# Second norms by chunk, the routing chain first in line, and the shared expert moved into the expert loop

### What does this kernel compute?

```python
    for l in range(DEPTH):                       # 2 layers
        ...                                      # norm, mixer
        xc = (xc + mc[:, None, 2] * oc).astype(x_prompt.dtype)
        xl = (xl + ml[:, None, 2] * ol).astype(x_sample.dtype)
        hc2 = modulate(rms_norm(xc, norm2_g[l]), mc[:, None, 3], mc[:, None, 4]).astype(xc.dtype)
        hl2 = modulate(rms_norm(xl, norm2_g[l]), ml[:, None, 3], ml[:, None, 4]).astype(xl.dtype)
        tok = jnp.concatenate([hc2.reshape(-1, D_MODEL), hl2.reshape(-1, D_MODEL)], axis=0)
        f = moe(tok, router_w[l], router_bias[l], exp_w_gate[l], exp_w_up[l], exp_w_down[l],
                sh_w_gate[l], sh_w_up[l], sh_w_down[l])
        ...                                      # x += gate * f

def moe(x, router_w, router_bias, w_gate, w_up, w_down, s_gate, s_up, s_down):
    scores = jax.nn.sigmoid((x @ router_w).astype(jnp.float32))       # 64 experts
    ...                                                               # best 4 of 8 groups, then best 6
    wts = wts / (jnp.sum(wts, axis=-1, keepdims=True) + 1e-20) * ROUTED_SCALE
    return routed_experts(x, idx, wts, w_gate, w_up, w_down) + swiglu(x, s_gate, s_up, s_down)

def swiglu(x, wg, wu, wd):
    return (jax.nn.silu(x @ wg) * (x @ wu)) @ wd                      # 1024 -> 256 -> 1024
```

### Which lines change?

- The second norm of each layer goes by the eight chunks of the features: each chunk is squared as soon as its part of the output projection is added, six squares are summed on VectorE, and the sum over partitions takes three products. Scaling and shifting are by chunk too, on VectorE and ScalarE, and the barrier behind the output projection is gone.
- The router computes the logits turned, 64 experts by 384 tokens, chunk by chunk; they are turned back behind the exponential. The products and steps that lead to the experts' order follow with no other products among them but the turning of the tokens' rows.
- The slots of tokens in the fixed units are computed from the routing mask directly (`f_pos`, `f_tab`), without the experts' order.
- The shared expert's three pieces are loaded ahead of units 22, 24 and 26, and its products are done at the ends of units 22 to 28, in one bank.

```diff
+SHARED_STEPS = {22: ["gate0"], 23: ["gate1"], 24: ["up0"], 25: ["up1"], 26: ["down00", "down01"], 27: ["down10", "down11"],
+                28: ["down20", "down21"]}
+SHARED_PIECES = (22, 24, 26)
+SHARED_DELAY = (6, 6, 10)
+SHARED_ENDS = (2, 4, 10)
...
-    return fixed + [p for p in order if UNITS[p[1]][p[2]] >= FIXED]
+    order = fixed + [p for p in order if UNITS[p[1]][p[2]] >= FIXED]
+    for k, u in enumerate(SHARED_PIECES):
+        order.insert(order.index(("gate", u, 0)), ("shared", k, 0))
+    return order
...
-        at["shared", l] = len(pieces)
-        add([w["sh_w_gate"][l].rearrange("(p c) n -> p c n", c=J), w["sh_w_up"][l].rearrange("(p c) n -> p c n", c=J)])
-        add([w["sh_w_down"][l].rearrange("(p c) n -> p c n", c=2)])
         at["experts", l] = len(pieces)
-        pieces += [None] * (3 * EXPERTS)
-        group += [group[-1]] * (3 * EXPERTS)
+        pieces += [None] * NPIECES
+        group += [group[-1]] * NPIECES
...
-                if n == q + 2 * RING + RING - 2:
-                    order = order[:2] + list(late) + order[2:]
-                    first_use.update({n + 2 + i: ("late", l) for i in range(LATE)})
-                if n == loops[0] + 3 * EXPERTS:
+                if n == q + 2 * RING + 4:
+                    order = list(late) + order
+                    first_use.update({n + i: ("late", l) for i in range(LATE)})
+                if n == loops[0] + NPIECES:
                     order = [i for i in order if i < RING]
+                order += [i for when, i in held_back if when == n]
                 at_slot[n] = order.pop(0)
-                order.append(at_slot[n])
+                i = n - loops[l]
+                if 0 <= i < NPIECES and PIECES[i][0] == "shared":
+                    held_back.append((n + SHARED_DELAY[PIECES[i][1]], at_slot[n]))
+                else:
+                    order.append(at_slot[n])
...
-                    sp.wait_ge(sem("one_hot_ready"), NU * l + 1)
+                    sp.wait_ge(sem("routing_steps"), 5 * (l + 1))
...
+                    if kind == "shared":
+                        sp.wait_ge(sem("shared_ready"), 10 * l + SHARED_ENDS[u])
+                        return
...
+                if kind == "shared":
+                    src = (w["sh_w_gate"], w["sh_w_up"], w["sh_w_down"])[u][l].rearrange("(p c) n -> p c n", c=2 if u == 2 else J)
+                    sp.dma_start(slot(n).rearrange("p (c k) -> p c k", c=2 if u == 2 else J), src)\
+                        .then_inc(sem("ring_loaded", slot_of[n]), 16)
+                    continue
...
+        OUT_BANKS = (0, 2, 3, 4, 5, 6, 7, 0)
...
+            def norm_of_chunks(l):
+
+                pe.wait_ge(sem("x_ready"), 9 * l + 7)
+                nc.tensor.matmul(bank[1][:, 0:NTOK], C["ones"], squares[:, 0, :], True, False)
+                for c in (6, 7):
+                    pe.wait_ge(sem("squares_ready"), h_before(2 * l + 2) + c + 1)
+                    last = nc.tensor.matmul(bank[1][:, 0:NTOK], C["ones"], squares[:, c, :], False, c == 7)
+                last.then_inc(sem("sumsq_ready"), 1)
...
+                    if j == J - 1:
+                        pe.wait_ge(sem("x_ready"), 9 * l + 1)
...
-                end_phase()
 
             def router(l):
-                pe.wait_ge(sem("h_ready"), 2 * l + 2)
                 pe.wait_ge(sem("parts_loaded"), 64 * l + 64)
-                for t in range(TILES):
-                    for c in range(J):
-                        last = nc.tensor.matmul(bank[2][:, 64 * t:64 * t + 64], hT[:, c, t * P:(t + 1) * P], m_router[:, c, :], c == 0,
-                                  c == J - 1)
+                for c in range(J):
+                    if c < 6:
+                        pe.wait_ge(sem("h_ready"), 7 * l + 2 + c)
+                    else:
+                        pe.wait_ge(sem("scaled_ready"), 7 * (l + 1))
+                    last = nc.tensor.matmul(bank[3][0:EXPERTS, 0:NTOK], m_router[:, c, :], hT[:, c, :], c == 0, c == J - 1)
                 last.then_inc(sem("logits_ready"), 1)
 
-                for k in range(6):
+                def turn_rows(k):
                     t, half = divmod(k, 2)
                     for i in range(4):
                         last = nc.tensor.transpose(bank[row_banks[k]][:, i * P:(i + 1) * P],
                                                    hT[:, 4 * half + i, t * P:(t + 1) * P], C["ident"])
                     last.then_inc(sem("rows_ready"), 1)
 
-                n = at["shared", l]
-                gate, up, dn = rows(n, J, FF), rows(n + 1, J, FF), rows(n + 2, 2, D)
-
-                def product(w_, b, half, chunks):
-
-                    for c in chunks:
-                        last = nc.tensor.matmul(bank[b][:, 0:NTOK], w_[:, c, half::2], hT[:, c, :], c == 0, c == J - 1)
-                    return last
-
-                def shared_down(t):
-
-                    for half in range(2):
-                        for c in range(2):
-                            last = nc.tensor.matmul(bank[shared_banks[t][half]][:, :], x_h[c][:, t * P:(t + 1) * P],
-                                      dn[:, c, half * 512:(half + 1) * 512], c == 0, c == 1)
-                    last.then_inc(sem("shared_ready"), 1)
-
-                loaded(n)
-                loaded(n + 1)
-                pe.wait_ge(sem("rows_saved"), 6 * l + 4)
-                product(gate, 6, 0, range(J))
-                product(up, 7, 0, range(J)).then_inc(sem("gu_ready"), 1)
-                product(gate, 4, 1, range(J))
-
-                pe.wait_ge(sem("routing_steps"), 4 * l + 1)
+                turn_rows(0)
+                pe.wait_ge(sem("logit_exps"), l + 1)
+                for t in range(TILES):
+                    last = nc.tensor.transpose(bank[2][:, 64 * t:64 * t + 64], m_wt[0:EXPERTS, t * P:(t + 1) * P],
+                                               C["ident"][0:EXPERTS, 0:EXPERTS])
+                last.then_inc(sem("logits_ready"), 1)
+                for k in range(1, 6):
+                    turn_rows(k)
+
+                pe.wait_ge(sem("routing_steps"), 5 * l + 1)
                 for t in range(TILES):
                     nc.tensor.matmul(bank[2][:, 192:256], C["ones"], m_t0[:, t, :], t == 0, t == 2)
                 for t in range(TILES):
                     last = nc.tensor.matmul(bank[2][0:EXPERTS, 448:449], m_t0[:, t, :], one_col, t == 0, t == 2)
                 last.then_inc(sem("routing_products"), 1)
-                product(up, 5, 1, range(0, 4))
-                pe.wait_ge(sem("routing_steps"), 4 * l + 2)
+                for t in range(TILES):
+                    o = FIXED * t
+                    for s in range(t):
+                        nc.tensor.matmul(f_before[:, o:o + FIXED], C["ones"], m_t0[:, s, 0:FIXED], s == 0, False)
+                    last = nc.tensor.matmul(f_before[:, o:o + FIXED], C["strict0"], m_t0[:, t, 0:FIXED], t == 0, True)
+                last.then_inc(sem("routing_products"), 1)
+                pe.wait_ge(sem("routing_steps"), 5 * l + 2)
                 for t in range(TILES):
                     last = nc.tensor.transpose(bank[3][0:EXPERTS, t * P:(t + 1) * P], m_w[:, t, :], C["ident"])
                 last.then_inc(sem("routingT_ready"), 1)
-                product(up, 5, 1, range(4, J)).then_inc(sem("gu_ready"), 1)
-                pe.drain().then_inc(sem("ring_released"), 1)
 
                 pe.wait_ge(sem("rows_saved"), 6 * (l + 1))
-                pe.wait_ge(sem("routing_steps"), 4 * l + 3)
+                picks(l, 0)
+                pe.wait_ge(sem("routing_steps"), 5 * l + 3)
                 nc.tensor.matmul(bank[0][0:1, 0:64], token_col[0:EXPERTS, :], m_pick, True, True)
                 last = nc.tensor.matmul(bank[0][0:1, 64:128], m_count_col, m_pick, True, True)
                 last.then_inc(sem("routing_products"), 1)
@@ -1192,26 +1222,39 @@
                               True)
                 last.then_inc(sem("routing_products"), 1)
                 nc.tensor.matmul(bank[3][0:EXPERTS, 0:NTOK], m_pick, m_wt[0:EXPERTS, :], True, True).then_inc(sem("routingT_ready"), 1)
-
-                pe.wait_ge(sem("routing_steps"), 4 * l + 4)
+                picks(l, 1)
+
+                pe.wait_ge(sem("routing_steps"), 5 * l + 4)
                 for t in range(TILES):
                     for s in range(t):
                         nc.tensor.matmul(bank[1][:, 64 * t:64 * t + 64], C["ones"], m_eq[:, s, :], s == 0, False)
                     last = nc.tensor.matmul(bank[1][:, 64 * t:64 * t + 64], C["strict0"], m_eq[:, t, :], t == 0, True)
                 last.then_inc(sem("routing_products"), 1)
-
-                loaded(n + 2)
-                pe.wait_ge(sem("hid_ready"), gates_before(l) - 1)
-                picks(l, 0)
-                pe.wait_ge(sem("hid_ready"), gates_before(l))
-                shared_down(0)
-                picks(l, 1)
-                shared_down(1)
                 picks(l, 2)
```

(184 more changed lines are left out.)

61 lines of the change are left out of this document (29 added, 32 removed).

### What did one profiled run look like?

The page is one execution under the profiler, slowest core; times in us unless marked ns, Lnnn a source line. Parts: engine busy times, 40 slices in busy tenths (PEclk is TensorE's granted clock), DMA queues, the critical chain, the costliest instruction groups (busy, mean ns, idle before and its releaser), DMA issues.

```text
span 2465.7 us, 36143 instructions
## 1 busy us (share of the span) xinstructions
PE 1922.5 (78%) x15073; PEld 1276.9 (52%) x15073; DVE 766.2 (31%) x1608; ACT 351.6 (14%) x797; POOL 307.5 (12%) x354
## 2 busy tenths in 40 slices
PE   4997799998889778687707998677878979668772
PEld 2445577787566444454403445566766645335441
DVE  1144455662411111111033465565342111111104
ACT  1003322310111011010100124111111101001000
POOL 0000234430011010011000000232001111001000
PEclk8997899988799898898857998788888999889886
DMA  7642232315259999999860122000225999999984
GB/s 297 220 185 62 87 122 75 107 35 205 102 207 400 421 419 415 413 408 410 344 245 34 68 69 95 1 1 10 108 94 210 379 421 420 416 415 409 411 340 190
DMA packets 124350, 571.46 MB, mean 232 GB/s; under 512 B 28224, under 2 KB 31936, under 8 KB 72720
## 3 DMA queue, kind: packets, MB, share of 16 engines
q1 hardware_dynamic: 85392, 496.07, 50.5%
q0 software_dynamic: 23136, 56.66, 6.0%
q10 hardware_dynamic: 15648, 16.28, 2.0%
HBM read 558.23 MB, written 40.08 MB: 243 GB/s over the span
## 4 chain that ended last, share of the span: by engine, by line
PE 48%; DMA 29%; DVE 11%; SPq 5%; issue 4%; ACT 1%; PEld 1%; ACTq 0%; PEldq 0%; POOL 0%; DVEq 0%; POOLq 0%
PE bank L735 8%; PE bank L1300 8%; DMA ring<-in_exp_w_down 7%; DMA arena<-in_exp_w_gate 6%; DMA ring<-in_exp_w_gate 5%; PE bank L838 5%; PE bank L1328 4%; SPq L376 4%; PE bank L1124 4%; DMA ring<-in_exp_w_up 3%; DMA arena<-choice_rows 3%; DMA arena<-in_exp_w_down 2%; PE bank L1152 2%; PE bank L688 2%; PE bank L718 1%
## 5 line engine op out<-in xcount | busy, mean ns | idle before, releaser
L1300 PE MATMUL bank<-ring,arena 128*64 128x256 f32 (+2 forms) x1728 | 262.1, 432 | 73.3 <-DMA arena<-in_exp_w_gate 28.9
L1300 PE MATMUL bank<-arena 128*64 128x256 f32 (+2 forms) x1632 | 298.7, 432 | 23.3 <-DMA ring<-in_exp_w_gate 15.2
L735 PE MATMUL bank<-ring,hT 128*128 128x512 f32 (+2 forms) x672 | 266.3, 554 | 20.3 <-DVE hT L1839 18.2
L1300 PEld LDWEIGHTS bank<-ring,arena 128*64 128x64 f32 (+2 forms) x1728 | 166.1, 149 | 143.8 <-issue 114.2
L1300 PEld LDWEIGHTS bank<-arena 128*64 128x64 f32 (+2 forms) x1632 | 177.3, 151 | 76.7 <-issue 46.7
L735 PEld LDWEIGHTS bank<-ring,hT 128*128 128x128 f32 x672 | 126.9, 197 | 158.6 <-issue 137.5
L2648 POOL TENSOR_TENSOR arena<-arena,consts 64x256 f32<-64x256 f32 x144 | 113.4, 788 | 764.5 <-DVE arena L2345 409.1
L1300 PE MATMUL bank<-params,arena 128*64 128x256 f32 (+2 forms) x736 | 144.2, 428 | 53.5 <-DMA arena<-in_exp_w_up 29.6
L838 PE MATMUL bank<-arena 64*64 64x64 f32 x4032 | 147.6, 228 | 30.7 <-DVE arena L2131 16.9
L838 PEld LDWEIGHTS bank<-arena 64*64 64x64 f32 x4032 | 135.4, 142 | 61.8 <-issue 55.6
L2566 DVE COPY arena<-bank 128x512 f32<-128x512 f32 x64 | 44.3, 692 | 376.9 <-PE bank L1288 376.9
(11 more groups left out here) (388 smaller groups left out, 2554.3 us busy)
## 6 DMA issues: line engine op xcount, KB each, us to landing
arena<-in_exp_w_gate SPq DMA_DIRECT2D x60, 1024.0 KB, 29.3
ring<-in_exp_w_down SPq DMA_DIRECT2D x58, 1024.0 KB, 27.7
ring<-in_exp_w_up SPq DMA_DIRECT2D x56, 1024.0 KB, 28.7
ring<-in_exp_w_gate SPq DMA_DIRECT2D x52, 1024.0 KB, 28.4
ring<-in_mod_w SPq DMA_DIRECT2D x48, 1024.0 KB, 6.7
arena<-in_exp_w_up SPq DMA_DIRECT2D x42, 1024.0 KB, 28.4
params<-in_exp_w_down SPq DMA_DIRECT2D x36, 1024.0 KB, 28.0
arena<-in_exp_w_down SPq DMA_DIRECT2D x34, 1024.0 KB, 29.2
```

The source lines that it names most:

```text
L735: last = nc.tensor.matmul(bank[k % 4][:, 0:b - a], hT[:, c, t * P:(t + 1) * P], rhs, c == 0, c == J - 1)
L1300: last = nc.tensor.matmul(bank[2 + u % 2][part, o:o + FF], g_xt[u % 2][:, c, part], rows(loops[l] + PIECE_AT[kind, u, j], J, FF)[:, c, :], ...
```

### What were the times without the change?

| what | value |
| --- | --- |
| time, median of 3 runs | 2468.1 us (2465.1 to 2470.67) |
| the profiled execution | 2467.53 us, span 2465.7 us |
| TensorE (PE) busy | 1922.5 us, 78% of the span |
| VectorE (DVE), ScalarE (ACT), GpSimd (POOL) busy | 766.2, 351.6, 307.5 us |
| moved by DMA | 571.46 MB, mean 232 GB/s |
| chain that ended last | PE 48%, DMA 29%, DVE 11%, SP's queue 5%, issue 4% |

### What was predicted before the run?

One chain bounds the time from output projection to expert loop, then the weight loads do. Gains of 44 + 40 less 15 us give 69 us, less 4 us for contention and waits: 2403 us, range 2382 to 2430.

### Did it help?

Run time went down by 1.4%.

| kernel | median, us (lowest to highest) | ratio to before, 95% interval |
| --- | --- | --- |
| before | 2466.6 (2465.06 to 2470.67) | |
| after | 2433.2 (2432.53 to 2434.77) | 0.9863 [0.9846, 0.988] |

The change takes 33 us off. The spans of the two profiled executions, 2465.7 and 2431.8 us, differ by 33.9 us, so the two traces can be compared for where it came from.

A forecast was written before the change was run, and what follows sets the result against it.

The forecast's parts named there:

- The head: From output projection to expert loop: unit 0's first slot reloaded 44 us earlier in layer 0, 40 in layer 1.
- The bytes: Late in the expert loop, 3.1 MB of shared weights join the full DMA queue: 7.7 us a layer at 406 GB/s.
- 4 us for contention at the loop's entry and waits in units 22 to 28: In the expert loop: 4 us taken off the 69 us sum for contention at entry and waits in those units.
- The strongest other way: Units 22 to 28: shared products, at least 28 us a layer, exceed TensorE's idle time; near 2480 us; slower given 0.05.

### Why the prediction named the right side and half the gain

**Cause of the measured outcome.** The kernel became 33 us faster, 2466.6 to 2433.2 us, because the expert loop gets going earlier while each loop became 21 us longer. The weights pass through slots, places on the chip for one piece of 1 MB; the first slot that unit 0, the loop's first expert, frees is reloaded 40.3 us earlier in layer 0 and, counted from that layer's output projection, 34.7 us earlier in layer 1. Of the 42 us lost in the two loops, 26 us are a place in the order of slots: the queue of loads waited at the shared pieces' slots (19.9, 22.0 and 30.4 us in layer 0) while slots behind them were free. With those slots put back where they are freed, and nothing else changed, the loops became 12.6 and 13.3 us shorter and the kernel took 2409.2 us. The other 16 us fit the shared weights' bytes, 15.5 us at 406 GB/s, which moved into a stretch with full queues; no run shows this by itself.

**The head, right in direction and nearly in size.** The prediction said that the gain ahead of the loop is how much earlier that first reload comes, and gave 44 and 40 us; 40.3 and 34.7 us were measured. Layer 0's steps by the traces:

| step | before | after | gained |
| --- | --- | --- | --- |
| end of output projection to first step on the logits | 608.09 to 639.35 us | 607.98 to 621.28 us | 18.0 us |
| from there to the first load by the order | to 668.18 us | to 642.28 us | 7.8 us |
| from there to the reload of unit 0's first slot | to 703.40 us | to 663.09 us | 14.4 us |

The first row was estimated at 17 us, the other two together at 27 us, and they gave 22.2 us. That the shared products themselves were on the chain was tested: cutting 68 of their 88 matmuls a layer in the kernel before took 20 us off the whole, and the reload came 15.9 and 8.6 us earlier. That is about a third of the head's 75.0 us. Two things were not in the estimate. The new steps for the fixed units add 2.5 us of waiting on VectorE ahead of the steps that sort the experts. And TensorE, with nothing but routing to do, runs that routing at the lower of its two clocks (below). The rest of the head's gain is read from the traces: what the chunked norm, the turned logits and the new placement of the fixed units bring each by itself was not tried.

**The bytes, right in size.** 7.7 us a layer for 3.1 MB at 406 GB/s were predicted. With the slots in order the loops were 8.5 and 7.4 us longer than before, and with most of the shared products cut as well 8.2 and 7.9 us, so it is not the products that were cut. That it is the bytes is argued from the size.

**The step that failed: 4 us for contention at the loop's entry and waits in units 22 to 28.** The forecast was 2403 us, a gain of 65 us: 84 us from the head, less 15 us for bytes, less these 4 us. Measured were 75 us, 16 us and 26 us, which leaves 33 us; so 22 of the missing 32 us lie in this term and 9 us in the head. The entry was not it: the loop's first 77 us moved 336 GB/s after the change and 335 GB/s before. The prediction counted how many slots are filled when the loop starts, which the change leaves at 14, and gave no term to the order in which slots come back. The diff showed that this order does not fit: with delays of 6, 6 and 10 pieces a shared slot returns after 5, 5 and 9 expert pieces, and its products free it after 9, 15 and 17. Counting pieces from the unit table would have shown it without any timing.

**The strongest other way, half right.** It said that in units 22 to 28 the shared products would exceed TensorE's idle time, slots come late and the queues run dry, with a time near 2480 us. The queues did fall to about half in three stretches, but TensorE's load was not the cause. The products took 34.4 us in layer 0, and TensorE was busy 18 to 19 of 20 us in those stretches. Yet moving the slots alone brought 24 us back with TensorE just as busy there, and cutting the products on top of that brought only 3.0 us more. With the slots left in the wrong place, cutting the products brought 14.3 us. The three waits at the shared slots fell from 72.3 to 65.2 us in layer 0 and from 73.5 to 62.3 us in layer 1, and the loops became 5.6 and 9.6 us shorter: shorter products end a hold sooner, which looks like relief of TensorE.

The Trainium skill, in "DMA: Bandwidth & Descriptors", section "Anatomy of one DMA — SWDGE (gpsimd) path", says that DMA engines do not wait on semaphores, and that any such wait happens on the issuing sequencer before dispatch. The trace agrees, here for loads issued from SP: the wait of 22.0 us at the up piece's slot stands in SP's queue, and from 1080 to 1100 us, within which most of it lies, the DMA share fell to 0.58.

### What carries over to other kernels?

When pieces of different lifetimes share one in-order queue of loads, put each slot back into the order at the place where its last use stands in the program, and count that place in pieces from the diff; a slot that comes back too early stops all loads behind it, whatever is free. A high busy share of the engine that frees the slots does not tell whether it is the limit: look at which instruction the queue's longest waits end on, and move that alone. Work moved off a chain into a stretch with a full transfer queue can be paid there by its bytes, here about 8 us a layer, while its products are nearly free, here 3.0 us in all.

### What did the runs show of the hardware?

The routing after the change runs on a TensorE with little to do. Windows of the kernel after the change, the routing's second half:

```profile
632.00:650.00 18.00, 15.74 (x69) 13.46 (x69) 8.98 (x44) 0.95 (x2) 2.38 (x2) 0.50 0.39 140
```

The granted clock is 0.50, the lower of the two levels (1.2 GHz); in the kernel before it was 1.00 (2.4 GHz) from 644 to 668 us, where shared products stood between the routing's. The same six products over the routing mask took 0.78 us there and 1.54 us after. TensorE had been busy for only 2.85 of the 12 us from 621 to 633 us. So part of what the shared products cost the chain they gave back in clock; an estimate from the 0.78 and 1.54 us is that at the higher clock the 15.74 us of products in this window would take about half, some of it on the chain. The Trainium skill, in "TensorE: Matmul & The Clock Gate", section "Part 1: The HAM clock gate (the "warmup" mystery)", says that "the default state is throttled, and activity releases the throttle". The trace agrees in part: the clock was 1.00 from 1040 to 1100 us in the loop, with TensorE busy for 18 to 19 of each 20 us, but it stayed at 0.50 from 632 to 650 us, although the profile counts TensorE busy for 15.74 of these 18 us. What a filler on TensorE would bring here was not tried.
